# Moving the low rows of the feed-forward operands to other offsets within 256 bytes

## The chip, the cores and the metric

The kernel runs on one core of a Trainium2 chip. The metric is the time on the device of one launch, in microseconds; three runs of the kernel before give 1704.13 us as their median (1700.52 to 1705.70).

## What is computed

One step of a decoder block for 256 prompt tokens and 8 sample tokens, 264 columns in all, everything in fp32. Four token mixers work on parts of one input projection, their outputs are gated and projected, and a gated feed-forward network (FFN) follows. The change touches only where operands of the FFN lie. Cut to that:

```python
z = x @ w_in                                   # 2048 columns in, mixers and gates out
m = sum_k sigmoid(gate_k) * (branch_k @ w_branch[k])
x = layer_norm(ALPHA * x + m @ w_out)          # this is x1 in the kernel
gate_ff, up_ff = split(x @ w_ffn_up, 2)        # 2048 -> 2 x 5632
x = layer_norm(ALPHA * x + (silu(gate_ff) * up_ff) @ w_ffn_down)   # 5632 -> 2048
```

## The kernel before

**Three products for one.** All large products are made in the fp32r type. A value is split into a high part and a low part, and each 128x128 tile of weights takes three matmuls into the same PSUM tile: high weights by high rows, high weights by low rows, low weights by high rows. In the FFN these are lines 1177, 1178 and 1179 (`products`), in the projections lines 816, 817 and 818. The moving operand is a row of 264 fp32 values in each of the 128 partitions (1056 bytes). Two output tiles are made from one input tile, so six matmuls in a row read the same pair of a high row and a low row: high, low, high, high, low, high. This text calls them a six. A chunk of weights (512 KB, loaded by SyncE, split by ScalarE into w_hi at line 1586 and by VectorE into w_lo at line 2395) holds 128x128 tiles for four sixes.

**The stages.** First the projections: `xh`/`xl` by w_in (with the small products of the mixers in between), the mixers' outputs `bh`/`bl` by w_branch, and `mh`/`ml` by w_out. Then the up stage of the FFN (`up_chunk`): 22 steps of 8 chunks, 176 chunks, 704 sixes with the operand `x1p`. In its first four steps (128 sixes) the matmuls are 266 columns wide, since two more columns carry gain and bias of the layer norm; the other 576 sixes are 264 wide. Then the down stage: 8 output pairs of 11 chunks, 88 chunks, 352 sixes with the operand `hp`. In chunk (4, 5), the 50th, a small fp32 sum (`layer_pivot`, line 839) is put between two sixes. After the last six come the statistics, the last layer norm and the stores of y.

**Where the rows lie.** In the FFN a tile's high and low rows lie in one slot of PAIR = 576 fp32 values (2304 bytes, nine times 256): the high row at its start, the low row LOW values later. `at_x1` is rounded up to a multiple of 256 bytes and each of the four groups of four tiles of x1 starts `shift` bytes behind it, so that every high row starts at 192 modulo 256. `at_hh` puts the high rows of the gated values (`hp`) at 192 as well. With LOW = 288 (1152 bytes) all low rows start at 192 + 1152 = 1344 bytes, which is 64 modulo 256. The functions `x1_h`, `x1_l` and `y_` (lines 451 to 461) give out these rows; the result y is built in the low rows of x1 (`yp`). In the up stage chunk j of a step reads group j mod 4, so a group is read for one chunk, four sixes, and then the next.

In the projections the rows stand close together, 1056 bytes apart, so that the start moves on by 32 bytes modulo 256 from tile to tile. Tile k of `xh` starts at 32k modulo 256 and tile k of `xl` at 128 + 32k; tile k of `mh` and tile k of `ml` both start at 128 + 32k. The weight tiles start at 128 modulo 256 everywhere. (These offsets follow from the addresses that the program gives its tensors.)

**What sets the order.** Each engine's instructions stand in a fixed order in the program, and semaphores hold them to each other. The order on all engines is the same before and after the change.

Of the kernel before, what the change touches and what calls it, by code (L numbers as in the profile page):

```python
# [17 lines left out]
TOK = SEQ + DEC  # L18
# [10 lines left out]
NEG = -1.0e30  # L29
COLS = 256  # L30
CK = 4
PAIR, LOW = 576, 288
HH_PHASE = 192
X1_PLACES = [(192, 288)] * 4
PAIR_X1 = KT * PAIR * 4 + 192
W = CK * COLS

# [194 lines left out]
def trunk(nc, A, O):  # L232
# [62 lines left out]
    def place(name, shape, dt, off):  # L295
        return nc.alloc_sbuf_tensor_at(name, shape, dt, offset=base + off)
# [49 lines left out]
    def fix(name, shape, dt=F32):  # L346
        n = 4
        for s in shape[1:]:
# [90 lines left out]
    minus = place("minus", [1, P], F32, at_sg)  # L439

    hp = place("hp", [P, D_FF // P, PAIR], F32R, at_hh)
    hh, hl = hp[:, :, 0:TOK], hp[:, :, LOW:LOW + TOK]
    x1_groups = [(place(f"x1p{g}", [P, CK, PAIR], F32R, at_x1 + g * CK * PAIR * 4 + shift),
                  place(f"yp{g}", [P, CK, PAIR], F32, at_x1 + g * CK * PAIR * 4 + shift), low)
                 for g, (shift, low) in enumerate(X1_PLACES)]

# [2210 lines left out]
```

## Time and profile before

| | |
|---|---|
| median of three runs | 1704.13 us |
| the profiled execution, its own time | 1702.31 us |
| its span, first to last instruction | 1700.4 us |
| mean granted TensorE clock | 0.997 of 2.4 GHz |
| TensorE matmuls busy | 1689.7 us, 99% |
| VectorE busy | 1076.0 us, 63% |
| ScalarE busy | 798.1 us, 47% |
| GpSimd busy | 142.3 us, 8% |

A matmul's record runs to the end of its pipeline, 0.28 us for 264 columns, while the next one starts about 0.12 us later. Busy shares say little here, then; the distance from start to start is what a matmul costs. It is read from the list of instructions in order of time, or from a stretch divided by the number of matmuls in it. Such a number counts those that are still in flight at the stretch's beginning as well, which are two.

### The profile page before, as it was taken

The page shows a single profiled execution, that of the slowest core. Times are in us where ns is not written, and L with a number is a line of the kernel's source. Part 1 is how long each engine was busy: PE and PEld are TensorE (multiplying, and loading weights), DVE is VectorE, ACT ScalarE, POOL GpSimd, SP SyncE. Part 2 cuts the span into 40 slices and gives each one's busy share as a digit, 9 for nine tenths or more (in the row PEclk, how much of TensorE's full clock was granted, in tenths as well). Part 3 has the DMA queues.
Part 4 walks back from the last instruction along what each step waited for, and adds up shares of the span by engine and source line. Part 5 has one row for each costly group of instructions (what it writes and reads, how often), then busy time and mean ns, then how long its engine had stood idle before and what let it go on. Part 6 is the DMA issues. An engine that isn't in the chain of part 4 may idle for free.

```text
span 1700.4 us, 33405 instructions
## 1 busy us (share of the span) xinstructions
PE 1689.7 (99%) x13806; PEld 1642.0 (97%) x13806; DVE 1076.0 (63%) x1275; ACT 798.1 (47%) x894; POOL 142.3 (8%) x148
## 2 busy tenths in 40 slices
PE   9999999999999999999999999999999999999998
PEld 8999998999999999999999999999999999999997
DVE  7888897766557666455688784444444444455655
ACT  5655544656444444444355563444434443333433
POOL 8200000000012555000000000000000000000000
PEclk9999999999999999999999999999999999999998
DMA  8566567776657888666556556656556565655652
GB/s 259 160 208 165 159 216 246 229 233 212 211 149 241 287 255 251 190 185 179 181 175 197 186 166 194 185 181 179 183 185 182 178 183 186 186 177 170 197 176 76
DMA packets 310582, 329.75 MB, mean 194 GB/s; under 512 B 12223, under 2 KB 292035, under 8 KB 310212
## 3 DMA queue, kind: packets, MB, share of 16 engines
q1 hardware_dynamic: 309068, 326.59, 62.7%
q8 instruction: 84, 1.38, 0.3%
q10 hardware_dynamic: 1400, 1.54, 0.3%
q14 instruction: 30, 0.25, 0.0%
HBM read 322.31 MB, written 5.77 MB: 193 GB/s over the span
## 4 chain that ended last, share of the span: by engine, by line
PE 98%; DVE 1%; DMA 0%; issue 0%; ACT 0%; SPq 0%; DVEq 0%
PE ps L816 16%; PE ps L817 16%; PE ps L818 16%; PE ps L1178 15%; PE ps L1177 15%; PE ps L1179 15%; PE ps L889 1%; PE ps L1066 1%; PE ps L924 1%; PE ps L854 0%; PE ps L832 0%; DMA w_in_ring<-in_w_in 0%; DVE w_split L1702 0%; PE ps L839 0%; PE ps L1269 0%; PE ps L867 0%
## 5 line engine op out<-in xcount | busy, mean ns | idle before, releaser
L2395 DVE TENSOR_TENSOR w_lo<-w_raw,w_hi 128x1024 fp32r<-128x1024 f32 x264 | 322.8, 1225 | 318.8 <-ACT w_hi L1586 315.8
L1702 DVE TENSOR_TENSOR w_split<-w_in_ring,w_split 128x1024 fp32r<-128x1024 f32 x276 | 351.2, 1276 | 234.3 <-ACT w_split L1290 224.3
L816 PE MATMUL ps<-xh,w_split 128*128 128x264 f32 x1680 | 481.2, 286 | 2.1 <-DVE w_split L1702 2.1
L1586 ACT ACTIVATE w_hi<-w_raw 128x1024 fp32r<-128x1024 f32 x264 | 279.8, 1061 | 429.8 <-PE ps L1179 425.0
L817 PE MATMUL ps<-xl,w_split 128*128 128x264 f32 x1680 | 477.9, 284 | 0.0
L818 PE MATMUL ps<-xh,w_split 128*128 128x264 f32 x1680 | 476.5, 284 | 0.0
L1290 ACT ACTIVATE w_split<-w_in_ring 128x1024 fp32r<-128x1024 f32 x276 | 291.2, 1059 | 352.1 <-DMA w_in_ring<-in_w_in 263.8
L1178 PE MATMUL ps<-x1p,w_hi 128*128 128x264 f32 (+1 forms) x1408 | 400.3, 284 | 0.0
L1177 PE MATMUL ps<-x1p,w_hi 128*128 128x264 f32 (+1 forms) x1408 | 399.0, 283 | 0.0
L1179 PE MATMUL ps<-x1p,w_lo 128*128 128x264 f32 (+1 forms) x1408 | 393.9, 280 | 0.0
L816 PEld LDWEIGHTS ps<-xh,w_split 128*128 128x128 f32 x1680 | 315.9, 188 | 18.1 <-issue 12.7
L817 PEld LDWEIGHTS ps<-xl,w_split 128*128 128x128 f32 x1680 | 315.9, 188 | 0.2
L818 PEld LDWEIGHTS ps<-xh,w_split 128*128 128x128 f32 x1680 | 315.9, 188 | 0.0
L1177 PEld LDWEIGHTS ps<-x1p,w_hi 128*128 128x128 f32 x1408 | 265.1, 188 | 0.0
L1179 PEld LDWEIGHTS ps<-x1p,w_lo 128*128 128x128 f32 x1408 | 265.0, 188 | 0.0
L1178 PEld LDWEIGHTS ps<-x1p,w_hi 128*128 128x128 f32 x1408 | 264.3, 188 | 0.0
L1178 PE MATMUL ps<-hp,w_hi 128*128 128x264 f32 x696 | 197.7, 284 | 0.0
L1177 PE MATMUL ps<-hp,w_hi 128*128 128x264 f32 x696 | 196.9, 283 | 0.0
L1179 PE MATMUL ps<-hp,w_lo 128*128 128x264 f32 x696 | 195.8, 281 | 0.0
L1177 PEld LDWEIGHTS ps<-hp,w_hi 128*128 128x128 f32 x696 | 130.9, 188 | 0.0
L1179 PEld LDWEIGHTS ps<-hp,w_lo 128*128 128x128 f32 x696 | 130.8, 188 | 0.0
L1178 PEld LDWEIGHTS ps<-hp,w_hi 128*128 128x128 f32 x696 | 130.7, 188 | 0.0
(499 smaller groups left out, 1787.6 us busy)
## 6 DMA issues: line engine op xcount, KB each, us to landing
w_in_ring<-in_w_in SPq DMA_DIRECT2D x210, 512.0 KB, 3.8
w_raw<-in_w_ffn_up SPq DMA_DIRECT2D x176, 512.0 KB, 4.1
w_raw<-in_w_ffn_down SPq DMA_DIRECT2D x88, 512.0 KB, 3.5
kv<-in_cache_k SPq DMA_DIRECT2D x64, 258.0 KB, 3.8
w_in_ring<-in_w_branch SPq DMA_DIRECT2D x32, 512.0 KB, 4.5
kv<-in_cache_v SPq DMA_DIRECT2D x64, 256.0 KB, 3.7
w_in_ring<-in_w_out SPq DMA_DIRECT2D x32, 512.0 KB, 3.4
x_t<-in_x SPq DMA_DIRECT2D x8, 264.0 KB, 7.0
```

Of the source, the lines that this page charges most:

```text
L816: nc.tensor.matmul(out, w_split[:, slot, 0, c], right_h[:, k, :], start=first, stop=False)
L817: nc.tensor.matmul(out, w_split[:, slot, 0, c], right_l[:, k, :], start=False, stop=False)
L818: ins = nc.tensor.matmul(out, w_split[:, slot, 1, c], right_h[:, k, :], start=False, stop=last)
L889: ins = nc.tensor.matmul(PS[32 * h:32 * h + DEC, bank, :].rearrange("p (a t) -> p a t", a=4), q_rows[:, h, b, :], kv[:, u % 2, :, h * P:h ...
L924: ins = nc.tensor.matmul(PS[32 * j:32 * j + 32, bank, :], ptt[:, 32 * (8 * b + 4 * half + j):32 * (8 * b + 4 * half + j) + 32], kv[:, u % ...
L1177: nc.tensor.matmul(out, w_hi[:, slot, c], rh, start=(first and kk == 0), stop=False)
L1178: nc.tensor.matmul(out, w_hi[:, slot, c], rl, start=False, stop=False)
L1179: ins = nc.tensor.matmul(out, w_lo[:, slot, c], rh, start=False, stop=(last and kk == CK - 1))
L1290: A_(w_split[:, n % RING, 0, :], w_in_ring[:, n % RING, 1, :], ACT.Copy).then_inc(sem("hi_done"), 1)
L1586: A_(w_hi[:, n % RING2, :], raw[:, n % RING2, :], ACT.Copy).then_inc(sem("hi2"), 1)
L1702: V.tensor_tensor(w_split[:, slot, 1, :], w_in_ring[:, slot, 1, :], w_split[:, slot, 0, :], ALU.subtract).then_inc(sem("lo_done"), 1)
L2395: V.tensor_tensor(w_lo[:, n % RING2, :], raw[:, n % RING2, :], w_hi[:, n % RING2, :], ALU.subtract).then_inc(sem("lo2"), 1)
```

## The change

Two constants are replaced. In x1's four groups the low rows now start 272, 280, 296 and 304 values behind the high rows, instead of 288 in all: at 0, 32, 96 and 128 modulo 256. In the gated values they start 312 behind, at 160 modulo 256. The high rows stay at 192. The slot of 576 values, the sizes, the instructions and their order on every engine stay as they are; what is changed in them is the address of the low rows that they read or write.

```diff
-PAIR, LOW = 576, 288
+PAIR, LOW_H = 576, 312
 HH_PHASE = 192
-X1_PLACES = [(192, 288)] * 4
+X1_PLACES = [(192, 272), (192, 280), (192, 296), (192, 304)]
 PAIR_X1 = KT * PAIR * 4 + 192
...
     hp = place("hp", [P, D_FF // P, PAIR], F32R, at_hh)
-    hh, hl = hp[:, :, 0:TOK], hp[:, :, LOW:LOW + TOK]
+    hh, hl = hp[:, :, 0:TOK], hp[:, :, LOW_H:LOW_H + TOK]
```

## Rows read from the trace of the kernel before

**Rows 1.** The page: TensorE's busy time, granted clock by slice, the chain's engines.

```profile
PE 1689.7 (99%) x13806; PEld 1642.0 (97%) x13806; DVE 1076.0 (63%) x1275; ACT 798.1 (47%) x894; POOL 142.3 (8%) x148
...
PEclk9999999999999999999999999999999999999998
...
PE 98%; DVE 1%; DMA 0%; issue 0%; ACT 0%; SPq 0%; DVEq 0%
```

**Rows 2.** Waits of TensorE: who it waited for, us, times, longest.

```profile
PE ps L816 <- DVE w_split L1702: 2.1, 2, 1.8
```

**Rows 3.** Matmuls by line and form, with counts: the FFN's three kinds.

```profile
L1178 PE MATMUL ps<-x1p,w_hi 128*128 128x264 f32 x1152 | 327.2, 284 | 0.0
...
L1178 PE MATMUL ps<-hp,w_hi 128*128 128x264 f32 x696 | 197.7, 284 | 0.0
...
L1178 PE MATMUL ps<-x1p,w_hi 128*128 128x266 f32 x256 | 73.1, 286 | 0.0
```

**Rows 4.** TensorE in six stretches: length, busy time, number of matmuls, clock, DMA.

```profile
700.00:800.00 100.00, 100.00 (x825) 1.00 0.63 179
860.00:910.00 50.00, 50.00 (x411) 1.00 0.61 198
930.00:1005.00 75.00, 75.00 (x611) 1.00 0.58 181
1036.00:1420.00 384.00, 384.00 (x3202) 1.00 0.59 182
1426.00:1566.00 140.00, 140.00 (x1169) 1.00 0.59 184
1572.00:1672.00 100.00, 100.00 (x826) 1.00 0.55 169
```

**Rows 5.** TensorE in order of time, up stage: start us, length us.

```profile
1299.94 0.28 PE L1177 MATMUL ps<-x1p,w_hi 128*128 128x264 f32 x1
...
1300.66 0.28 PE L1177 MATMUL ps<-x1p,w_hi 128*128 128x264 f32 x1
```

**Rows 6.** The same, projection: first matmuls of tiles 0, 6, 7, 8 of xh.

```profile
761.87 0.28 PE L816 MATMUL ps<-xh,w_split 128*128 128x264 f32 x1
...
766.25 0.28 PE L816 MATMUL ps<-xh,w_split 128*128 128x264 f32 x1
...
766.97 0.28 PE L816 MATMUL ps<-xh,w_split 128*128 128x264 f32 x1
...
767.71 0.28 PE L816 MATMUL ps<-xh,w_split 128*128 128x264 f32 x1
```

**Rows 7.** The same, tile 14 of xh in a later pass, and tile 15.

```profile
801.24 0.28 PE L816 MATMUL ps<-xh,w_split 128*128 128x264 f32 x1
...
801.95 0.28 PE L816 MATMUL ps<-xh,w_split 128*128 128x264 f32 x1
```

**Rows 8.** The same, first matmuls of tiles 0, 2, 3, 4, 8 of mh.

```profile
831.91 0.28 PE L816 MATMUL ps<-mh,w_split 128*128 128x264 f32 x1
...
833.36 0.29 PE L816 MATMUL ps<-mh,w_split 128*128 128x264 f32 x1
...
834.08 0.29 PE L816 MATMUL ps<-mh,w_split 128*128 128x264 f32 x1
...
834.84 0.28 PE L816 MATMUL ps<-mh,w_split 128*128 128x264 f32 x1
...
837.79 0.28 PE L816 MATMUL ps<-mh,w_split 128*128 128x264 f32 x1
```

**Rows 9.** The same, down stage around the sum of chunk (4, 5).

```profile
1568.86 0.61 PE L839 MATMUL ps<-acc_d,ones 128*128 128x264 f32 x2
1569.11 0.48 PE L1177 MATMUL ps<-hp,w_hi 128*128 128x264 f32 x1
```

**Rows 10.** Line 2406 on two tiles: least, median, greatest ns.

```profile
L2406 DVE TENSOR_TENSOR xp<-xp,mu_r x8: 700/702/704, 944.6 to 994.9; 128x528 f32<-128x528 f32 x8
L2406 DVE TENSOR_TENSOR yp<-yp,mu_r x4: 707/708/709, 1683.6 to 1695.5; 128x528 f32<-128x528 f32 x4
```

## The prediction

> **What bounds the kernel now.** Read the page first: TensorE's matmuls are busy for 99% of the span, the granted clock is at its upper level (2.4 GHz) in every slice but the last, which shows 8 tenths, and the chain of work that ended last runs through TensorE for 98% [rows 1]. The list of waits comes next. Behind its first microsecond TensorE waited on another engine for 2.1 us in total, twice, and both waits are in the projections [rows 2]. So weights are always there in time, and the FFN takes what its matmuls take from start to start. A longer or shorter step of TensorE goes into the time one for one.
>
> The third view is TensorE in stretches, where a start-to-start time is the length by the count less two. In the up stage, from 1036 to 1420 us, 3200 matmuls take 384 us: 120.0 ns each, 0.720 us for a six. In the down stage the same 120.0 ns hold from 1426 to 1566 us (1167 matmuls in 140 us), and then from 1572 to 1672 us it is 100 us by 824, 121.4 ns, 0.728 us for a six. The 266-column steps, 930 to 1005 us, take 123.2 ns, 0.739 us for a six. The projections take 121.5 ns from 700 to 800 us, 0.729 us for a six, and w_out's product, 860 to 910 us, takes 122.2 ns, 0.734 us [rows 4]. All are the same instruction at the same granted clock of 1.00, but for 266 columns in one row. DMA moves about as much in each of them, and TensorE waits in none. What does differ between them is where the moving rows start.
>
> The last view, TensorE in order of time, shows that this is no accident. In the up stage a six takes 1300.66 less 1299.94, 0.72 us [rows 5], and the stretch shows that this holds for 533 sixes on end. In the projections the start moves by 32 bytes from tile to tile, and the sixes differ: over tiles 0 to 7 the eight take 5.84 us, 0.730 each, but tile 6, with its high rows at 192 and its low rows at 64 like the FFN's, takes 0.72, and tile 7 (224 and 96) takes 0.74 [rows 6]. Tile 14, which lies at 192 and 64 too, takes 0.71 in another pass [rows 7]. In w_out's product, where both rows start at the same offset, the sixes of tiles 0 to 7 take 5.88 us, 0.735 each; tile 2 (192 and 192) takes 0.72, tile 3 (224 and 224) takes 0.76 [rows 8]. The start of the rows is therefore worth up to some 0.04 us in a six, and the FFN sits at a good place now.
>
> One thing more belongs to this reading. The down stage changes from 0.720 to 0.728 us for a six at one point, 1568.9 us, where the small sum is put in between [rows 9]. Neither the addresses nor the operands change there, only how one matmul lines up with the next. So one pair of offsets has at least two rhythms, and the rhythm depends on how it is entered.
>
> **The change part by part.** No instruction is added, removed or moved, and no queue or wait changes. What changes is the start of one of the two rows that each six reads.
>
> *The matmuls.* These are 576 sixes of 264 columns in the up stage and 128 of 266, and 352 in the down stage, of which 200 (50 chunks of four) lie ahead of the sum and 152 behind it. The counts follow from 1152, 256 and 696 matmuls of line 1178, two in each six, with the last chunk's four sixes on lines of their own [rows 3]. Call x the extra time of a six over 0.720 us, in the new places, and let the 266-column six take the same x over its 0.739. The sum is 576x + 128x + 200x + 152(x - 8 ns), so 1056x less 1.2 us.
>
> No row shows a pair of the new kind: high rows at 192 with low rows at 0, 32, 96, 128 or 160. The bounds come from the nearest rows. The lower one is x = 0, the place of now, which gives -1.2 us, since the slower rhythm behind the sum may go. The upper one is x = 15 ns, the mean of sixes in w_out's product (0.735), which gives 15.8 less 1.2, +14.6 us. Between them stands the mean over all starts in the projections, 0.730 or, over the longer stretch, 0.729: x = 9 ns and 9.5 less 1.2, +8.3 us. Two sixes with high rows at 192 and low rows at different places, 0.72 at 64 and 0.72 at 192, speak for the high row having most of the say, and the high rows stay. Against that, each six ends in the rhythm of its neighbours, and the 0.74 of the tile behind may be a debt of the 0.72. I take x = 5 ns, somewhat nearer to the mean than to now. That is 5.3 less 1.2, +4.1 us.
>
> In the up stage the low offset now changes with each chunk, every four sixes, so a rhythm has 2.9 us to settle. In the projections it has a single six. That makes the up stage more like the first half than it was, and is the reason why I don't take x = 0. In the down stage the place is one and the same for all 352 sixes, and it is the single place that has the largest weight: a third of the sum.
>
> *The writes and reads of VectorE and ScalarE.* They touch the low rows too, and their time depends on the place a little at most: the same operation takes 702 ns on xp and 708 on yp [rows 10]. Both engines have spare time in the FFN, under the cover of TensorE. Without that cover, behind the last six, some 15 operations on yp stand in the row that ends the kernel; at 7 ns each this is 0.1 us either way. I take it at nothing.
>
> *The stores of y.* They read the moved rows, in pieces of the same 1056 bytes. All but the last are covered by the arithmetic of the tail. I take them at nothing, too; a tenth of a microsecond either way is their bound by the differences seen between places on VectorE.
>
> The profiled execution took 1702.31 us, 1.9 us more than its span of 1700.4, and lies 1.8 us below the median of the three runs, 1704.13. Against its own time the sum is 1706.4; against the median 1708.2. I give 1708.
>
> **The rivals.** *The start makes a real loss (slower).* The five places behave like the average of the first half, or worse. The mechanism is the one that the rows show: the next matmul begins later by some ns when the two streams of operands meet badly. For it speaks that both averages over many places are above the FFN's 0.720, and that the FFN's place is among the best seen in either product. Against it speaks that high rows at 192 were good with both partners. It costs +8.3 us at x = 9, 1712.4, and at most +14.6, 1718.7. It decides from x = 6 ns on, where 6.3 less 1.2 makes 5.1 us, 0.3% of the time. That is about what a measurement of this kernel can tell from no change.
>
> *The new places are better (faster).* Tile 14's 0.71 shows that there are shorter sixes than the FFN's [rows 7]. At x = -10 ns in all places the sum is -10.6 less 1.2, -11.8 us: 1692.3. For it speaks only that single kind of six, at 192 and 64, and the FFN doesn't reach it at that very place in 533 sixes on end. Five different places would all have to do better. To pass 0.3% takes an x of -4 ns on the mean.
>
> *The place of the low row does nothing.* What the rows show would then come from the high rows and from the rhythm alone. The time is 1704.1, or 1703 if the slower rhythm behind the sum goes. The two sixes at 192, with low rows at 64 and at 192, both 0.72, would agree. The rows that speak against it are the averages: both products run through all eight starts of the high row, and they still differ, 0.729 to 0.734 [rows 4]. The Trainium skill, in "SBUF — State Buffer", section "Who interferes with whom", gives TensorE two independent read ports, one for the moving operand and one for the weights, and says that it never waits on anyone; by that rule, in which the start of a row has no place, the sum would be nothing. The trace doesn't agree, with 0.72 beside 0.76 us in one and the same pass.
>
> **How the numbers follow.** The forecast (x around 5 ns, between 0 and 6) has 0.42, the loss 0.38 in all its sizes from x = 6 to x = 15, the gain 0.10, and no effect of the low row 0.10. Within 0.3% are the forecast and the case of no effect, 0.52. Slower is 0.38, faster 0.10. The range leaves out most of the gain and the top of the loss: 1700 is x = -3, 1718 is x near 14.5. The median's own spread, 1700.5 to 1705.7 in three runs, lies within it. The forecast alone would reach from 1703 to 1709.
>
> **What would show it.** In the stretches of the changed kernel 1036 to 1420 us should hold fewer than 3202 matmuls, some 3180 at x = 5. In order of time, the sixes of the up stage should differ by group, in a pattern of four chunks; if all are 0.72, the low row's place does nothing. The down stage at 160 should show one rhythm ahead of the sum and perhaps another one behind it. If its early part is over 0.726, the loss is likely to be the case. VectorE, ScalarE and the waits should look as before; a wait of TensorE in the FFN, or a longer tail than 20 us, would be something that I have not seen. The prediction is wrong if the mean six lies below 0.717 or above 0.734 us.

## The result, and the profile after

The changed kernel takes 1708.96 us (median of six runs, 1707.44 to 1710.32), beside 1702.81 us for the kernel before (six runs, 1700.11 to 1705.70). The ratio on record is 1.0039 with a 95% interval of 1.0028 to 1.0050: slower by some 6.6 us. (It isn't the quotient of the two medians, which is 1.0036 or 6.15 us; the ratios further down differ from their medians' quotients by up to 0.0012, too.) The forecast was 1708 with a range of 1700 to 1718.

The profiled execution took 1708.96 us with a span of 1706.9 us, 6.5 us more than before. The head of its page shows the same work, the same shares and the same clock as in [rows 1]:

```profile
span 1706.9 us, 33405 instructions
...
PE 1696.1 (99%) x13806; PEld 1647.8 (97%) x13806; DVE 1081.5 (63%) x1275; ACT 798.7 (47%) x894; POOL 141.2 (8%) x148
...
PEclk9999999999999999999999999999999999999998
```

The waits of TensorE still lie in the projections and mixers, ahead of the FFN (besides these two rows one of 0.4 us in a mixer, and 1.1 us at the start):

```profile
PE ps L816 <- DVE w_split L1702: 1.4, 3, 0.8
...
PE ps L816 <- ACT gate L1310: 0.5, 1, 0.5
```

The time is in the stretches. Of the changed kernel, with the same ones as [rows 4] (length and busy time, matmuls, clock, DMA share, GB/s):

```profile
700.00:800.00 100.00, 100.00 (x825) 1.00 0.62 179
860.00:910.00 50.00, 50.00 (x410) 1.00 0.59 191
930.00:1005.00 75.00, 75.00 (x607) 1.00 0.59 181
1036.00:1420.00 384.00, 384.00 (x3182) 1.00 0.58 182
1426.00:1566.00 140.00, 140.00 (x1153) 1.00 0.55 178
1572.00:1672.00 100.00, 100.00 (x822) 1.00 0.54 175
```

The projections hold the same 825 matmuls. The up stage holds 3182 in place of 3202: 120.75 ns from start to start, less the two in flight. The early down stage holds 1153 in place of 1169, 121.6 ns, and that without a DMA or an engine that it waits for. In order of time, the first matmuls of four chunks in a row and of the next, groups 0, 1, 2, 3 and 0 again, are these (start us, length us):

```profile
1243.50 0.28 PE L1177 MATMUL ps<-x1p,w_hi 128*128 128x264 f32 x1
...
1246.42 0.28 PE L1177 MATMUL ps<-x1p,w_hi 128*128 128x264 f32 x1
...
1249.30 0.28 PE L1177 MATMUL ps<-x1p,w_hi 128*128 128x264 f32 x1
...
1252.18 0.28 PE L1177 MATMUL ps<-x1p,w_hi 128*128 128x264 f32 x1
...
1255.10 0.28 PE L1177 MATMUL ps<-x1p,w_hi 128*128 128x264 f32 x1
```

A chunk is 24 matmuls, 2.880 us in the kernel before. Here group 0 (low rows at 0) takes 2.92, groups 1 and 2 (32 and 96) 2.88 each, and group 3 (128) 2.92. Over all 17 steps behind the first of 264 columns, the means are 2.920, 2.880, 2.880 and 2.913 us, and the greatest deviation is 1 ns. This pattern recurs in every step, while ScalarE, VectorE and the DMAs do quite different things beside it.

By stage, from the starts of the first and the last matmuls in both traces: the up stage, up to the first matmul of the down stage, grew by 3.3 us (510.2 to 513.5), the down stage by 2.4 us (255.1 to 257.5), the tail by nothing. The first half (from the program's first matmul to the first of the up stage), which the change doesn't touch, is 0.8 us longer in this execution (914.3 beside 913.5 us); in all the traces of this study it takes 912.9 to 915.7 us, so that is no part of the change. 3.3 + 2.4 + 0.8 is the 6.5 us of the span, and the 5.7 us of the FFN are 0.33% of the time, within the interval of the ratio.

In what follows a chunk's time is read in that way, from the starts, or from a stretch: its length by the matmuls less two, times 24. The latter is good to one matmul, which is 0.1% in 125 us and 0.5% in 22 us. A pace that repeats like this is called a rhythm, as in the prediction.

### The profile page after: what moved, and what is told of

It reads as the page before. It is cut to its first block, busy times and chain, and to the rows that moved or that the text cites. A ratio compares the mean times of both kernels' runs of the same rounds, so it can differ in the third digit from the quotient of the medians.

```text
span 1706.9 us, 33405 instructions
## 1 busy us (share of the span) xinstructions
PE 1696.1 (99%) x13806; PEld 1647.8 (97%) x13806; DVE 1081.5 (63%) x1275; ACT 798.7 (47%) x894; POOL 141.2 (8%) x148
## 4 chain that ended last, share of the span: by engine, by line
PE 93%; POOL 3%; DVE 1%; DMA 1%; issue 1%; ACT 0%; SPq 0%; DVEq 0%; POOLq 0%; ACTq 0%
PE ps L1179 15%; PE ps L1178 15%; PE ps L1177 15%; PE ps L816 14%; PE ps L817 14%; PE ps L818 14%; PE ps L889 1%; PE ps L1066 1%; DVE w_split L1702 1%; DMA w_in_ring<-in_w_in 0%; PE ps L854 0%; PE ps L924 0%; POOL v_sum L779 0%; PE ps L839 0%; PE ps L1269 0%
## 5 line engine op out<-in xcount | busy, mean ns | idle before, releaser
L1179 PE MATMUL ps<-x1p,w_lo 128*128 128x264 f32 (+1 forms) x1408 | 400.3, 284 | 0.0
```

What stands on the lines that cost most here:

```text
L1179: ins = nc.tensor.matmul(out, w_lo[:, slot, c], rh, start=False, stop=(last and kk == CK - 1))
```

## The experiments

### Each part alone (e1, e2)

Of the change, e1 keeps the new places of x1 alone:

```diff
-PAIR, LOW_H = 576, 312
+PAIR, LOW_H = 576, 288
```

> The low rows of x1 as in the change (0, 32, 96, 128), those of the gated values back at 64. Theory A, each pair of places has its own rhythm: the 264-column chunks of the up stage take 2.920, 2.880, 2.880 and 2.913 us by group as in the changed kernel, the down stage is that of the kernel before (2.880 us a chunk, 2.915 behind the small sum), and the time is 3.3 us over the kernel before. Rival B, a rhythm is carried from stage to stage: the down stage, entered from another up stage, takes another time than before, up to 2.92 us a chunk ahead of the sum, and the time is up to 6 us over before.

Measured: 1705.71 us beside 1701.96, ratio 1.0023 (1.0014 to 1.0032). The stretches of e1 (up stage, down stage ahead of the sum and behind it):

```profile
1045.00:1420.00 375.00, 375.00 (x3108) 1.00 0.58 181
1440.00:1565.00 125.00, 125.00 (x1044) 1.00 0.57 181
1610.00:1675.00 65.00, 65.00 (x537) 1.00 0.49 157
```

The chunks by group are those of the changed kernel to the nanosecond, 3.3 us over before. The down stage is that of the kernel before, with 1044 and 537 matmuls in these stretches in both. So far theory A stands.

e2 keeps the new place of the gated values alone:

```diff
-X1_PLACES = [(192, 272), (192, 280), (192, 296), (192, 304)]
+X1_PLACES = [(192, 288)] * 4
```

> The low rows of the gated values at 160 as in the change, those of x1 all back at 64. Theory A: every 264-column chunk of the up stage takes 2.880 us, every chunk of the down stage 2.922 us ahead of the sum and behind it, and the time is 2.4 us over the kernel before (50 chunks by 42 ns and 37 by 7 ns). Rival B: the down stage's rhythm depends on how it is entered, and it takes 2.88 us a chunk in some part.

Measured: 1703.90 us beside 1701.96, ratio 1.0019 (1.0010 to 1.0028). The up stage is back at 2.880 us a chunk, the down stage at 2.923 ahead of the sum and behind it, 2.4 us over before. The two parts add up to the 5.7 us of the whole change: 3.3 and 2.4 us by the traces. The timed runs agree within their intervals, 0.23% and 0.19% beside 0.39%.

### One place for all (e3, e4)

If a pair of places has its own time, then all low rows at 32, the place of a fast group, must cost nothing, and all low rows at 0 must cost most.

```diff
-PAIR, LOW_H = 576, 312
-X1_PLACES = [(192, 272), (192, 280), (192, 296), (192, 304)]
+PAIR, LOW_H = 576, 280
+X1_PLACES = [(192, 280)] * 4
```

> All low rows at 32, in x1 and in the gated values. Theory A: the up stage takes 2.880 us for each 264-column chunk and 2.973 for each 266-column one, 0.4 us in all over the kernel before; the down stage takes 2.880 ahead of the sum. Behind the sum it takes 2.880 if the slower rhythm belongs to the pair 192 and 64 (1.3 us under before), 2.915 if every pair has one. The time is within 1 us of the kernel before. Rival N, the extra time of groups 0 and 3 comes from the change of place between chunks: the same numbers here, since no place changes.

Measured: 1705.97 us beside 1701.96, ratio 1.0035 (1.0022 to 1.0048), and not within 1 us of it. The stretches of e3:

```profile
1045.00:1420.00 375.00, 375.00 (x3099) 1.00 0.58 181
1440.00:1565.00 125.00, 125.00 (x1034) 1.00 0.56 180
...
1578.00:1678.00 100.00, 100.00 (x836) 1.00 0.53 169
```

The up stage takes 375 us by 3097, 2.906 us a chunk, where the changed kernel took 2.880 with the same pair of places. The down stage takes 2.907 ahead of the small sum and then 2.880. The whole up stage takes 515.0 us beside 510.2, and the down stage 255.1 us in both kernels, so the FFN is 4.8 us longer, 0.28%. Both theories had expected 2.880 from the start, and both fall. The kernel before went from fast to slow at that sum [rows 9]; this one goes from slow to fast.

e4 has 272 in all places, low rows at 0.

> All low rows at 0, in x1 and in the gated values. Theory A: every 264-column chunk of the up stage takes 2.920 us and every 266-column one 2.987, the down stage 2.920: 5.8, 0.9 and 2.2 us, 8.9 us over the kernel before. Rival N, groups 0 and 3 are slow in the changed kernel only because the place changes from chunk to chunk: chunks near 2.880 us, and a time within 1 us of before.

Measured: 1708.37 us in one run, beside 1701.96. Its trace shows 2.915 us a chunk in the mean in both stages, with some 2.912, 2.912 and 2.923 us in turn, a pattern that recurs every three chunks, where theory A wanted 2.920 and rival N 2.880. The nearer one is A, but the rhythm is another than the one that group 0 has in the changed kernel. The stretches of e4:

```profile
1045.00:1420.00 375.00, 375.00 (x3089) 1.00 0.58 180
1440.00:1565.00 125.00, 125.00 (x1032) 1.00 0.57 182
```

That leaves theory C: a pair of places admits several rhythms, each of which keeps itself up, and what comes ahead decides which of them is taken.

### Breaks in the row of matmuls (e5, e6, e11)

e5 is e3 with a break in the up stage, a fp32 sum like the one in the down stage:

```diff
             up_chunk(Z_STEPS, j, x1_high, x1_low)
+            if j == 3:
+                nc.tensor.matmul(PS[:, 7, 0:TOK], ones[:, :], pivot[:, 0, :], start=True, stop=True)
```

> All low rows at 32, and one small fp32 sum of 264 columns (its result isn't used) put into the up stage behind the fourth 264-column chunk. Theory C, a pair of places has several rhythms and a break in the row of matmuls decides which one follows: the chunks take 2.907 us ahead of the sum and 2.880 behind it, as they did in the down stage around its sum, so 3.7 us less in the up stage than without it; the down stage then starts at 2.880. Rival D, the 2.907 us belong to the pair and the stage: 2.907 before and behind.

Measured: 1702.67 us in one run, beside 1701.66 in one run of the kernel before. Stretches of e5, as those of e3:

```profile
1045.00:1420.00 375.00, 375.00 (x3127) 1.00 0.59 182
1440.00:1565.00 125.00, 125.00 (x1044) 1.00 0.57 183
1578.00:1678.00 100.00, 100.00 (x828) 1.00 0.52 164
```

With one matmul added ahead of it, the first stretch holds 3127 matmuls in place of 3099. From the starts it is 2.907 us a chunk ahead of the added sum, and 2.880 for every chunk of the up stage behind it but the first, 139 in all. The down stage starts at 2.880, and its own sum now leads the other way, to 2.907. All with the same places. So theory C holds here and rival D falls. The up stage is 3.3 us shorter than in e3 (511.7 beside 515.0 us; the expected 3.7 had left out the added matmul's own 0.46 us).

e6 is the kernel before with a second sum:

```diff
                 if (m, kc) == (4, 5):
                     layer_pivot(1)
+                if (m, kc) == (5, 5):
+                    pe.wait_ge(*told("empty_l_c", 2))
+                    nc.tensor.matmul(PS[:, 7, 0:TOK], ones[:, :], pivot[:, 0, :], start=True, stop=True)
```

> The kernel before, with all low rows at 64, and a second small fp32 sum (its result isn't used) in the down stage behind chunk (5, 5), 11 chunks behind the first. Theory C: the chunks take 2.880 us ahead of the first sum and 2.915 between the two, and another one behind the second, 2.880 if it leads back; the same 2.915 would mean that this rhythm is kept over a break. Rival D, the slower rhythm is that of the late down stage, whatever stands in it (the residual work of VectorE on the low rows begins there): 2.915 behind the second as well.

Measured: 1702.78 us in one run, beside 1701.66. Stretches of e6, between the two sums and behind the second:

```profile
1578.00:1600.00 22.00, 22.00 (x184) 1.00 0.60 195
1612.00:1677.00 65.00, 65.00 (x538) 1.00 0.45 144
```

Read from the starts, the chunks took 2.880, then 2.911, 2.915 and 2.921 in turn between the sums, and the same three in turn behind the second. The break is answered by the same rhythm; by itself this doesn't tell theory C from rival D. e5 does: in e3 and e5 the late down stage does the same work, and it is the fast part of the one and the slow part of the other. e11 does it once more: the kernel before with the gated values' low rows at 32 (`LOW` = 280) and e6's second sum.

> The low rows of x1 at 64 as in the kernel before, those of the gated values at 32, and a second small fp32 sum (its result isn't used) in the down stage behind chunk (5, 5). At 32 the sum led from 2.907 to 2.880 us a chunk in e3 and from 2.880 to 2.907 in e5. Theory C, place and break together set the rhythm that follows: it leads over and back, so the three parts of the down stage take either 2.907, 2.880 and 2.907 or 2.880, 2.907 and 2.880, and which of the two depends on how the down stage is entered from an up stage at 64. Rival: the second sum leaves the rhythm as it is, as it did at 64 in e6.

Measured: 1708.97 us in one run, beside 1702.80; its tail is 2.1 us longer than in the profile of the kernel before (see the last section). Stretches of e11: ahead of the first sum, between the two, behind the second:

```profile
1440.00:1565.00 125.00, 125.00 (x1025) 1.00 0.56 178
1578.00:1600.00 22.00, 22.00 (x186) 1.00 0.55 175
1612.00:1677.00 65.00, 65.00 (x539) 1.00 0.48 155
```

The second sum leads from 2.880 to 2.907 (read from the starts; the 22 us by 184 are too short to tell), as theory C had it and its rival had not. But the first part is neither of the two that theory C had named: 125 us by 1023 is 2.933 us a chunk, a third rhythm of the pair 192 and 32, which e3 and e5 did not show. The one difference between e11 and e3 ahead of this point is the low rows' place in the up stage, 64 in place of 32. So the rhythm in which the down stage starts is handed on from the up stage. Rival B of e1 was right in kind, though it found nothing there.

### A version that might have won (e9)

```diff
-PAIR, LOW_H = 576, 312
-X1_PLACES = [(192, 272), (192, 280), (192, 296), (192, 304)]
+PAIR, LOW_H = 576, 296
+X1_PLACES = [(192, 288)] * 4
```

> The low rows of x1 at 64 as in the kernel before, those of the gated values at 96. A version that might beat both: the up stage keeps 2.960 and 2.880 us a chunk. In the down stage the changed kernel's group at 96 took 2.880. If the pair at 96 has that rhythm alone, the chunks take 2.880 ahead of the small sum and behind it, 1.3 us (0.08%) under the kernel before, which is less than the timing can tell; the trace can. If it has others too, as 32, 64 and 160 have, one of the two parts shows it, 2.90 to 2.93 us.

Measured: 1704.70 us beside 1702.75, ratio 1.0016 (1.0006 to 1.0026). The stretches of e9:

```profile
1440.00:1565.00 125.00, 125.00 (x1025) 1.00 0.56 178
1578.00:1678.00 100.00, 100.00 (x825) 1.00 0.53 168
```

2.933 us a chunk ahead of the sum and 2.916 behind it. The pair at 96, fast in the changed kernel's up stage, is slower here than any pair was in the down stages of the kernel before, the changed kernel and e1 to e6, when entered from an up stage at 64; e11 shows the same 2.933 for the pair at 32, entered in the same way. With this the numbers of a place taken from one kernel say nothing safe about another kernel. What was left to win was 1.3 us, the 37 chunks behind the sum; e3, e8 and e10 got it and lost more elsewhere, and no version beats the kernel before. The one down stage that came out shorter is e5's, 254.8 beside 255.1 us, behind an up stage that is 1.5 us longer.

### Relative to what the place counts (e7, e8, e10)

e7 is the changed kernel with all moving rows 64 bytes further on, the weights where they were:

```diff
-HH_PHASE = 192
-X1_PLACES = [(192, 272), (192, 280), (192, 296), (192, 304)]
-PAIR_X1 = KT * PAIR * 4 + 192
+HH_PHASE = 0
+X1_PLACES = [(256, 272), (256, 280), (256, 296), (256, 304)]
+PAIR_X1 = KT * PAIR * 4 + 256
```

> The changed kernel with every row of the FFN's operands 64 bytes further on: high rows at 0, low rows of x1 at 64, 96, 160 and 192, those of the gated values at 224; the weight tiles stay at 128. Theory R, what counts is the distance between a high row and its low row: the up stage takes 2.920, 2.880, 2.880, 2.913 us by group and the down stage 2.923, as in the changed kernel. Theory S, the place itself counts, or its distance to the weight tile's: other numbers, mostly above, since 224 and 0 were the slow starts in the projections; 2.91 to 2.96 us in the mean.

Measured: 1717.00 us in one run, beside 1701.66. Stretches of e7:

```profile
1045.00:1420.00 375.00, 375.00 (x3067) 1.00 0.57 178
1440.00:1565.00 125.00, 125.00 (x1018) 1.00 0.56 180
```

2.930, 2.947, 2.937 and 2.933 us by group, and 2.955 in the down stage. The distance from high row to low row is the same as in the changed kernel, so theory R falls. e8 moves the weight tiles as well (and a few waits at the change of stages, so that the moved tiles don't meet the old ones):

```diff
-    raw = place("w_raw", [P, RING2, W], F32, RING2 * CB)
-    w_hi = place("w_hi", [P, RING2, W], F32R, 2 * RING2 * CB)
-    w_lo = place("w_lo", [P, RING2, W], F32R, 0)
+    raw = place("w_raw", [P, RING2, W], F32, RING2 * CB + 64)
+    w_hi = place("w_hi", [P, RING2, W], F32R, 2 * RING2 * CB + 64)
+    w_lo = place("w_lo", [P, RING2, W], F32R, 64)
```

> As e7, and the weight tiles 64 bytes further on as well, at 192. If the distance between the moving rows and the weight tile counts, all distances are those of the changed kernel and so are the chunks: 2.920, 2.880, 2.880, 2.913 and 2.923 us. If the place of the moving rows by itself counts, the numbers are those of e7.

Measured: 1706.54 us in one run, beside 1701.66. First matmuls of chunks of groups 0, 1, 2, 3 and 0 in e8, and its two stretches of the down stage:

```profile
1244.64 0.28 PE L1177 MATMUL ps<-x1p,w_hi 128*128 128x264 f32 x1
...
1247.56 0.28 PE L1177 MATMUL ps<-x1p,w_hi 128*128 128x264 f32 x1
...
1250.44 0.28 PE L1177 MATMUL ps<-x1p,w_hi 128*128 128x264 f32 x1
...
1253.32 0.28 PE L1177 MATMUL ps<-x1p,w_hi 128*128 128x264 f32 x1
...
1256.23 0.28 PE L1177 MATMUL ps<-x1p,w_hi 128*128 128x264 f32 x1
```

```profile
1440.00:1565.00 125.00, 125.00 (x1029) 1.00 0.56 181
1580.00:1680.00 100.00, 100.00 (x835) 1.00 0.53 169
```

2.920, 2.880, 2.880 and 2.913 us, as in the changed kernel, and also 2.987, 2.972, 2.968 and 2.987 in the 266-column steps, and 2.923 in the down stage up to the sum. By moving the weights 64 bytes e7's 2.94 became this. (The span is 2.4 us under the changed kernel's: 1.6 us less in the down stage, 1.9 in the tail, 0.5 in the first half, and 1.7 us more in the up stage, whose first chunk took 4.58 us behind the changed waits. On the tail see the last section.) Moving rows and weights together by 64 bytes leaves the chunk times up to the sum as they were, and moving the rows alone doesn't. So what counts is where the moving rows start relative to where the weight tiles start. Behind the sum e8 runs at 2.880, where the changed kernel stayed at 2.923: the operands of the sum (`ones`, `acc_d`) had kept their places, so they now stood otherwise to the rows. That reading of the last point is argued, not tried.

e10 keeps the distance of 128 bytes between high and low rows and moves the pair:

```diff
-PAIR, LOW_H = 576, 312
-X1_PLACES = [(192, 272), (192, 280), (192, 296), (192, 304)]
+PAIR, LOW_H = 576, 296
+X1_PLACES = [(192, 288), (128, 288), (64, 288), (0, 288)]
```

> High and low rows of x1 keep their distance of 128 bytes modulo 256, but the groups start at 192, 128, 64 and 0 (low rows at 64, 0, 192, 128); the weight tiles stay at 128; the gated values as in e9. Theory S, the distance to the weight tile counts: the groups take different times, 2.88 for the first if it is entered well, the group with its high rows at 0 or 64 more than 2.90. Theory R, the distance between high and low row is enough: 2.880 in all groups.

Measured: 1706.39 us in one run, beside 1702.75 (median of 16). The groups take 2.922, 2.913, 2.921 and 2.924 us. Theory R falls here as well. Theory S is not borne out by this run either: the groups with high rows at 64 and 0 are over 2.90, as it had it, but all four lie within 0.011 us of each other, and its price was off for group 0, which has the very places of the kernel before and takes 2.922 among these neighbours. That the distance to the weights counts rests on e7 and e8. Stretches of e10:

```profile
1045.00:1420.00 375.00, 375.00 (x3085) 1.00 0.58 180
1440.00:1565.00 125.00, 125.00 (x1031) 1.00 0.56 181
1578.00:1678.00 100.00, 100.00 (x836) 1.00 0.53 169
```

The down stage has e9's places and starts at 2.916 and not at 2.933 (1029 and 1023 matmuls in the same 125 us), then goes over to 2.880 at the sum: the pair at 96, too, has at least three rhythms.

## Why the prediction was right

**The bound.** That TensorE's start-to-start time goes into the total one for one held: the FFN grew by 5.7 us by its matmuls alone, and in no trace did TensorE wait for another engine in the FFN, but for 1.5 us at the start of e8's up stage, whose waits had been changed.

**The up stage.** The prediction set x, the extra time of a six, at 5 ns. The 264-column sixes show (2.920 + 2.880 + 2.880 + 2.913) / 4 = 2.898 us a chunk, 0.7246 us a six, x = 4.6 ns. The 266-column ones show 2.978 a chunk, 0.7446 over 0.740, x = 4.6 ns as well. The term came out at 3.3 us where the prediction had 3.5. That it came so near is in part luck. No row gave 5 ns, it was chosen between 0 and 9, and other arrangements of such places had x = 6.7 ns (e3), 8.9 ns (e4) and 10.0 ns (e10, whose high rows moved too) in the 264-column sixes of this stage. The pattern by group, foreseen as a sign, was there, and so was the count of some 3180 matmuls (3182).

**The down stage.** This term was mis-sized. The prediction took the same 5 ns for its single place and wrote 1.0 less 0.5 us for the parts ahead of and behind the sum. It measured x = 10.7 ns ahead of it (2.923 us a chunk), 2.1 us, and 0.3 us behind it, where the slower rhythm of the kernel before (2.916) gave way to one slower by 7 ns and not to a faster one: 2.4 us. By the prediction's own words a part above 0.726 us a six would speak for the loss, and at 0.731 the down stage did.

**The sum.** 4.1 us were forecast, and the FFN measured 5.7; the timed ratio means 6.6, with 4.8 to 8.5 as its interval. The median of 1708.96 lies 1 us above the point, and that too is in part luck: the forecast stood on 1704.13 us for the kernel before, which came out at 1702.81 over six runs. From there the same sum gives 1706.9, 2.1 us too low, and most of that is the down stage. The interval's lower end, 0.28%, still falls within the 0.3% of no change and its centre over it, so timing alone doesn't decide between the forecast and the loss. By the traces the mean x is (5.7 + 1.2) / 1.056 = 6.5 ns, just beyond the point of 6 at which the loss was to begin. The case that came true is thus the lower edge of the loss, which had been given 0.38, and not the forecast with its 0.42.

**The reasons.** The prediction read a place as having a worth, and drew its bounds from sixes at such places in the projections. The bounds of 0 and 15 ns held, with 4.6 and 10.7. The reason behind them was only half of it. e3, e5 and e11 show three rhythms, 2.880, 2.907 and 2.933 us a chunk, for one and the same pair of places; e10 shows the pair of the kernel before at 2.922. The remark that one pair has at least two rhythms, made on the row of the small sum, should have had more weight than the table of places. It would also explain that tile 14's 0.71 was never reached in 533 sixes, since a six among changing neighbours and a rhythm that keeps itself up are different things; no run tried this. That two streams of operands "meet badly" stays a picture: e7 and e8 show that their relative start matters, and no run shows what happens there.

**The rivals.** *The start makes a real loss* is what the down stage did, with 10.7 ns a little above the 9 of the projections' mean, and the up stage did not. *The new places are better* fell, in every kernel: no chunk of 264 columns in any of them stayed below 2.880 us. *The place of the low row does nothing* fell with e2, where that place alone was changed, with a ratio whose interval excludes 1. e7 and e8 show that the two operands of a matmul are not indifferent to each other: 64 bytes more in the address of the weights take the up stage from 519.4 to 515.2 us, with the moving rows where they were (1.5 us of waiting in e8 included). The Trainium skill, in "SBUF — State Buffer", section "Who interferes with whom", gives TensorE two independent read ports and says that it never waits on anyone. The second agrees with the traces, in which no engine but the one of e8's changed waits holds TensorE up in the FFN. The first doesn't carry as far as the prediction took it: the section is about engines in each other's way and is silent on where an operand starts, so that the sum "would be nothing" was more than it says.

**VectorE, ScalarE and the stores.** They cost nothing, as forecast: from the last matmul of the down stage to the last one of all it is 12.40 us in both kernels, and 20.4 us to the end of the span. (Both traces have the same kind of tail; the last section tells of others.)

## What to carry to other kernels

Where matmuls follow each other without a gap, the time from start to start can depend on where their operands start, here by 0 to 2.6% (2.880 to 2.955 us a chunk), without any wait, clock or DMA that would show it. Read it from the starts in order of time, in long stretches, and look for a point where it changes while nothing else does. Don't pick addresses from a table of places measured in other surroundings: try the whole arrangement, and treat a small matmul put between others as something that may change the pace of the hundreds that follow.

## What was not expected of the hardware

- TensorE's pace in a long row of equal matmuls is a steady pattern that repeats to the nanosecond: 2.880 us for 24 matmuls, or 2.907, or 2.911, 2.915 and 2.921 in turn. From matmul to matmul these three repeat after 3, 6 and 9 matmuls, and the 2.923 of the changed down stage after 15. Each was the same in executions of different kernels, and the DMA engines at 0.45 to 0.60 of their time in the FFN's long stretches, VectorE and ScalarE beside it didn't disturb it.
- The same operands at the same places have several such patterns (192 and 32: 2.880, 2.907, 2.933), and one fp32 matmul of 264 columns between two of them (it adds 0.46 us) can lead from one pattern to another, in either direction. It doesn't always: at 64 the second sum of e6 and at 160 the sum of e2 left the pattern as it was.
- The pattern depends on the moving rows' start relative to the weight tiles' (e7 and e8, one shift of 64 bytes); places were tried in steps of 32 bytes. With every pair of high rows at 192 whose low rows were at 32, 64 or 96, and with the pair of 160 under moved weights, 2.880 us was reached somewhere. Why that is the least, what in the reads of the two operands meets, and whether a pattern can be forced, stays open.
- Two columns more (266 for 264) cost 3.3 ns a matmul in the kernel before, 0.740 beside 0.720 us for six, where two in 264 would be 0.9 ns in proportion, as an estimate. This price depends on the place as well: in e7 it is 0.9 ns in group 3 (2.955 beside 2.933 us a chunk) and 3.8 ns in group 0 (3.021 beside 2.930).
- The tail is not as fixed as it looks. In the profiled executions of the kernel before, the changed one and e6 it takes 12.4 us from the last matmul of the down stage to the last of all, in those of e1 to e5 and e7 to e10 10.7 us, in that of e11 14.5 us. The granted clock tells them apart. In the tail four fp32 matmuls take 1.16 us at 2.4 GHz and 2.13 us at 1.2 GHz (the two rows). In the kernel before the clock fell between them, at 1688.9 us (0.61 in the stretch from 1688 us on), 8.9 us behind the last matmul of the down stage. Until then TensorE had shown no idle time, but started an fp32 matmul only every 0.27 us. In e11 it fell after 6.5 us. In the nine traces with 10.7 us it fell 10.8 us or more behind that matmul, when the last one of all had begun at least; in e3 at 1696.7 us (0.71 in the stretch from 1695 us on), where the last had ended at 1696.0. What makes it fall sooner or later is open. Two rows and three stretches of the tail of the kernel before, then three stretches of e3 (length and busy time, matmuls, clock, DMA share, GB/s):

```profile
1686.67 1.16 PE L1266 MATMUL ps<-yp,ident 128*128 128x264 f32 x4
...
1688.84 2.13 PE L1266 MATMUL ps<-yp,ident 128*128 128x264 f32 x4
```

```profile
1684.00:1688.00 4.00, 4.00 (x16) 1.00 0.00 0
1688.00:1692.00 4.00, 4.00 (x11) 0.61 0.57 203
1692.00:1696.00 4.00, 1.02 (x3) 0.50 0.41 143
```

```profile
1687.00:1691.00 4.00, 4.00 (x17) 1.00 0.00 0
1691.00:1695.00 4.00, 4.00 (x16) 1.00 0.21 74
1695.00:1699.00 4.00, 1.00 (x4) 0.71 0.74 263
```

  That is 1.7 to 3.8 us which have nothing to do with the change. The timed runs of one kernel may differ for the same reason: e3's with a mean granted clock of 0.998 took 1705.24 to 1706.11 us, those with 0.995 or 0.996 took 1710.02 to 1710.65. No trace of the latter was kept, so this is argued. Differences of this size were read from the stages in the traces and not from the times.
